# A two-block transformer kernel: one compression product, the compressed branch and the weight loads change their places

### What is the reference?

```python
def second_block(x, ...):
    h = x
    mix = nsa_gmlp_mixer(rms_norm_2(h, norm_mix_pre), w_in, ...)
    h = h + rms_norm_2(mix, norm_mix_post)
    ffn = swiglu_ffn(rms_norm_2(h, norm_ffn_pre), w_gate_up, w_down)
    return h + rms_norm_2(ffn, norm_ffn_post)

def compress_tokens(t, pos_emb, w1, w2):          # keys and values of the compressed branch
    blocks = ...                                   # overlapping blocks of tokens
    return jax.nn.gelu((blocks + pos_emb).reshape(...) @ w1) @ w2

# in nsa_gmlp_mixer, per head:
p_c = masked_softmax(q kc^T + bias);  o_c = p_c vc     # compressed branch
p_s = masked_softmax(q kb^T + bias);  o_s = p_s vb     # selected branch
p_w = masked_softmax(q kw^T + bias);  o_w = p_w vw     # window branch
o = gate0 * o_c + gate1 * o_s + gate2 * o_w
gm = gelu(u) * (w_s @ layer_norm(gelu(v)) + b_s)       # gated MLP
return concat([o, gm]) @ w_out
```

### What does the change do?

The fourth part of the compression product moves behind the last transpose of the selected branch, right in front of that branch's last key transposes and y product. The compressed branch's transposes ("hid_t") come one step later, its second product ("cmpkv") behind the third window score and its gate, and its scores ("cs") behind the first window transposes. On the SyncE queue the first two items are issued two load groups earlier and wait for other events; items 2 to 4 go ahead of the second half of the first output product's weights; the small constants stay in a function of their own; items 5 and 6 go in front of the stores of h and no longer wait for the gather that reads h back.

```diff
 OWN_REST = [
-    ("qt", "win", 0), ("to", "slc", 1), ("ln_b",), ("qt", "win", 1), ("hidden", 3), ("to", "slc", 2), ("qt", "win", 2), ("to", "slc", 3), ("qt", "win", 3),
-    ("oo", "slc"), ("hid_t",), ("so", "win", 0), ("so", "win", 1), ("coef", "win", 0), ("cmpkv",), ("so", "win", 2), ("coef", "win", 1), ("cs",),
-    ("sv",), ("to", "win", 0), ("so", "win", 3), ("mt", 0), ("coef", "win", 2), ("to", "win", 1), ("coef", "win", 3), ("cs_b",), ("out2", 0),
+    ("qt", "win", 0), ("to", "slc", 1), ("ln_b",), ("qt", "win", 1), ("to", "slc", 2), ("qt", "win", 2), ("to", "slc", 3), ("hidden", 3), ("qt", "win", 3),
+    ("oo", "slc"), ("so", "win", 0), ("hid_t",), ("so", "win", 1), ("coef", "win", 0), ("so", "win", 2), ("coef", "win", 1), ("cmpkv",), ("to", "win", 0),
+    ("cs",), ("sv",), ("so", "win", 3), ("mt", 0), ("coef", "win", 2), ("to", "win", 1), ("coef", "win", 3), ("cs_b",), ("out2", 0),
     ("to", "win", 2), ("ct",), ("to", "win", 3), ("co",), ("oo", "win"), ("xm",), ("gains",),
...
             def load_first_items():

-                sp.wait_ge(sc_out, nth["S", "swa", 3, 1] + 1)
+                sp.wait_ge(sc_in, nth["Z", 3, 2] + 1)
+                sp.wait_ge(tr_in, nth["qt", "swa", 3] + 1)
                 load_item(0)
                 load_item(1)

             def load_other_items():

+                sp.wait_ge(sc_out, nth["S", "swa", 3, 1] + 1)
                 sp.wait_ge(o_in, nth["OP", "swa", 1] + 1)
                 for i in range(2, EARLY_SLOTS - 2):
                     load_item(i)
+
+            def load_own_smalls():
+
                 sp.dma_start(fold[:, :], c["fold"]).then_inc(s_own_in, 16)
...
             def load_next_items():

                 sp.wait_ge(xt_lo, nth["xt", "out1", 3, 1] + 1)
-                sp.wait_ge(s_chunk, 16)
                 for i in range(EARLY_SLOTS - 2, EARLY_SLOTS):
                     load_item(i)
...
-                index["out1", 1, 0]: [load_x_again, load_gain, load_small2],
-                index["in2", 0, 0]: [load_first_items],
-                index["in2", 0, 1]: [load_other_items],
-                index["in2", 1, 0]: [lambda: store_h(0), lambda: store_h(1)],
-                index["in2", 1, 1]: [load_next_items, load_own_bias],
+                index["out1", 0, 1]: [load_first_items],
+                index["out1", 1, 0]: [load_x_again, load_gain, load_other_items, load_small2],
+                index["in2", 0, 1]: [load_own_smalls],
+                index["in2", 1, 0]: [load_next_items, lambda: store_h(0), lambda: store_h(1)],
+                index["in2", 1, 1]: [load_own_bias],
```

### Where does the old version spend its time?

How to read it: one execution, slowest core, us unless ns; L and a number is a source line. 1 busy time by engine, 2 the same in 40 slices (tenths; PEclk the granted TensorE clock), 3 DMA queues, 4 the chain that set the end, 5 groups by cost and what they waited for, 6 DMA issues and landing times.

```text
span 496.6 us, 7307 instructions; the slowest of 8 cores (491.0 to 496.6 us)
## 1 busy us (share of the span) xinstructions
PE 470.0 (95%) x2724; PEld 338.4 (68%) x2724; DVE 231.6 (47%) x521; ACT 214.1 (43%) x453; POOL 180.7 (36%) x221
## 2 busy tenths in 40 slices
PE   7999989999999999998998999999999978999995
PEld 6869767778776777776676788898678654433331
DVE  1677835353255248998544555151346664200001
ACT  3744335354264348537656723238522752210010
POOL 3869752565332324448222147545130220000000
PEclk9989998999999999999999999999999987999999
DMA  7833689222220202020220468977999999999992
GB/s 215 244 103 115 111 221 235 55 101 84 86 85 1 86 0 86 1 86 5 81 84 1 133 139 311 362 255 247 293 321 279 317 310 341 344 359 311 335 341 121
DMA packets 38095, 89.47 MB, mean 180 GB/s; under 512 B 9077, under 2 KB 19866, under 8 KB 32684
## 3 DMA queue, kind: packets, MB, share of 16 engines
q1 hardware_dynamic: 37236, 86.82, 55.9%
q10 hardware_dynamic: 600, 1.39, 1.1%
q0 software_dynamic: 224, 0.79, 0.5%
HBM read 86.58 MB, written 4.50 MB: 183 GB/s over the span
## 4 chain that ended last, share of the span: by engine, by line
PE 71%; DMA 11%; DVE 8%; ACT 5%; issue 3%; SPq 1%; DVEq 0%; ACTq 0%
PE psum L1293 40%; PE psum L1779 6%; DMA own_weights<-in_own_weights_dram 5%; PE psum L1476 3%; PE psum L1446 3%; PE psum L1495 2%; DMA RAW<-in_w_in_dram 2%; PE psum L1549 2%; PE psum L1520 2%; DMA decay_scratch<-fox_c 2%; PE psum L1742 2%; PE psum L1588 1%; ACT prob L1959 1%; PE psum L1616 1%; DMA fox_c<-decay_scratch 1%
## 5 line engine op out<-in xcount | busy, mean ns | idle before, releaser
L1293 PE MATMUL psum<-WR,XT 128*128 128x512 f32 (+2 forms) x1140 | 270.5, 384 | 1.5 <-POOL WR L2603 1.2
L1293 PEld LDWEIGHTS psum<-WR,XT 128*128 128x128 f32 x1140 | 199.4, 190 | 36.0 <-POOL WR L2603 2.1
L2603 POOL TENSOR_TENSOR WR<-RAW,WR 128x256 fp32r<-128x256 f32 (+2 forms) x192 | 147.0, 793 | 169.6 <-ACT WR L1843 169.6
L1843 ACT ACTIVATE WR<-RAW 128x512 fp32r<-128x512 f32 (+2 forms) x96 | 54.6, 587 | 43.7 <-DMA RAW<-in_w_in_dram 13.5
L2637 POOL TENSOR_TENSOR own_st<-own_st,st 128x1 f32<-128x1 f32 (+1 forms) x5 | 2.9, 579 | 118.1 <-DVE own_st L2214 91.4
L1959 ACT ACTIVATE prob<-prob,st 128x256 f32<-128x256 f32 (+3 forms) x48 | 25.2, 526 | 33.2 <-DVE st L2379 24.2
L1779 PE MATMUL psum<-own_weights,X 128*64 128x512 f32 (+1 forms) x192 | 38.8, 559 | 0.1
L2637 POOL TENSOR_TENSOR st<-st 128x8 f32<-128x8 f32 (+1 forms) x14 | 23.7, 1696 | 22.9 <-DVE st L2301 19.6
L1779 PEld LDWEIGHTS psum<-own_weights,X 128*64 128x64 f32 x192 | 13.4, 137 | 22.8 <-issue 22.5
L1495 PE MATMUL psum<-ident_sb,prob 128*128 128x128 f32 x108 | 18.2, 285 | 4.4 <-ACT prob L1959 2.0
L1495 PEld LDWEIGHTS psum<-ident_sb,prob 128*128 128x128 f32 x108 | 12.6, 143 | 12.5 <-issue 4.2
(11 more groups left out here) (290 smaller groups left out, 654.3 us busy)
## 6 DMA issues: line engine op xcount, KB each, us to landing
own_weights<-in_own_weights_dram SPq DMA_DIRECT2D x41, 1024.0 KB, 13.5
RAW<-in_w_in_dram SPq DMA_DIRECT2D x7, 1024.0 KB, 6.1
RAW<-in_w_in_dram SPq DMA_DIRECT2D x13, 512.0 KB, 5.7
own_weights<-in_own_weights_dram SPq DMA_DIRECT2D x8, 768.0 KB, 15.8
RAW<-in_w_out_dram SPq DMA_DIRECT2D x4, 1024.0 KB, 6.6
RAW<-in_w_in_dram SPq DMA_DIRECT2D x4, 768.0 KB, 13.3
x_T_raw<-in_x_T_dram SPq DMA_DIRECT2D x8, 256.0 KB, 8.9
x_and_h<-in_x_dram SPq DMA_DIRECT2D x1, 2048.0 KB, 10.5
```

The costliest lines, as they stand in the source:

```text
L1293: last = pe.matmul(outp, stationary(x), moving(y), start=start and n == 0, stop=stop and n == 2)
L1843: act.activation(WR[:, s % RING, 0, 0:w], RAW[:, g % 2, q, 0:w], ACT.Copy).then_inc(w_hi, 1)
L2603: last = pool.tensor_tensor(WR[:, s % RING, 1, lo:hi], RAW[:, g % 2, q, lo:hi], WR[:, s % RING, 0, lo:hi].bitcast(F32), ALU.subtract)
```

### How fast was the old version?

| what | value |
|---|---|
| median of 3 runs | 500.29 us (499.29 to 503.63) |
| profiled execution | 498.37 us |
| span of its slowest core (core 3) | 496.6 us, mean granted clock 0.981 |
| spans of cores 0, 5, 7 | 495.1, 496.5, 496.4 us, clock 0.990, 0.993, 0.984 |
| TensorE busy | 470.0 us, 95% of the span |
| chain that ended last | PE 71%, DMA 11%, DVE 8%, ACT 5% |
| HBM traffic | 86.58 MB read, 4.50 MB written |

### What did the forecast say?

TensorE and the weight stream end together, so both must come earlier: 1 to 2 us counted for each, the smaller gain ruling, about 2 us. Forecast 498.3 us, range 494.8 to 501.3.

### Did it help?

The edit cost 2.0% of the run time.

The kernel became slower: 510.16 us against 499.61 us (medians of 10 runs each), ratio 1.0198 with a 95% interval of 1.0165 to 1.023. The spans of cores 2 to 7 were 501.4 to 508.6 us in the profile after; those of the eight cores before were 491.0 to 496.6 us.

What follows compares the result with a forecast made beforehand.

Steps and rivals of the forecast that it cites:

- items 0 to 4 move into time when the queue was idle: Weight stream: items 0 to 4 load earlier; with items 5 and 6, 2 MB, about 6 us, leaves the crowded stretch.
- a gain for the stream of the last items: End of the weight stream: it gains 4 us at most from the earlier loads, counted as 1 to 2 us.
- early items that delay the output product's weights: Output product: the strongest way to a loss, alongside selected-branch transposes waiting for ScalarE; 1 to 3 us lost, some 502 us.
- The filled gap in front of the y product: Selected branch on TensorE: the fourth compression part fills the 1.17 us gap, within TensorE's gain of 1 to 2 us.
- two gaps of the compressed branch shrink: Before its second product and scores: some of 0.84 and 0.93 us hidden, within TensorE's gain of 1 to 2 us.
- The clock: TensorE at half speed around 408 us: closer order may keep the clock up, about 2 us more back; even odds.
- the last 33 items can't start before the product in2 frees their places: End of the weight stream: held until 387 us, about 32.5 MB, 97 us, so not landed before some 485 us.

### Why was the prediction wrong?

I had predicted 498.3 us, a gain of about 2 us, and gave 0.05 to a loss of over 1%. The kernel took 510.16 us against 499.61 us.

- **The main cause: three weight items, 3.1 MB, now stand in the queue ahead of the second half of the first block's output weights, which TensorE needs soon after.** With them ahead these weights landed 30.3 us after the load of x, without them 20.9 us (means over the eight cores). So TensorE stood for 7.55 us (mean of cores 2 to 7). Then its clock was at half speed, and the next 60 products took 15.8 us in the mean instead of 13.9 us. Together that is 9.4 us, nearly the whole loss: on these cores the first compression part starts 10.1 us later than before, 395.2 us against 385.1 us. With items 2 to 6 put back, and items 0 and 1 early and the new order kept, the largest wait there was 0.90 us and the kernel took 502.0 and 505.6 us, beside 500.8 to 503.8 us of the kernel before on the same chip.
- **The step that failed: "items 0 to 4 move into time when the queue was idle".** It holds for items 0 and 1, issued near 240 us where the kernel before moves nothing (0 GB/s from 241 to 246 us on core 3). It doesn't hold for items 2 to 4: they are issued at 276 us, right behind the 2 MB of x and ahead of a load with a deadline. I had costed the earlier loads only as a gain for the stream of the last items. One sentence did name what came, early items that delay the output product's weights, but gave it 1 to 3 us without a sum; it measured 9.4 us. The sum was to be had before the run. At the 335 GB/s of the last items' stream, 3 items of 1.05 MB take 9.4 us. In the kernel before the weights landed 23.35 us after x on core 5, and TensorE waited 0.43 us for them there, so they were due 22.9 us after x. In the mean they landed at 20.9 us, a slack of 2.0 us: that leaves a wait of 7.4 us, and 7.4 us was the mean over the eight cores.
- **The held issue of the tiny position rows is a symptom.** These are four loads of 4 KB each in single words. Their issue on SyncE grew from 8.7 to 15.9 us and stands on the chain of waits, but with the items behind them and still ahead of the weights it was 8.8 us again, and the weights landed no earlier (31.1 us). With the rows and the other small loads moved behind the weights, the weights were issued 3.7 us after x and still landed only 24.3 us after it. What stood ahead of the weights set their landing, not when they were issued. The Trainium skill, "DMA: Bandwidth & Descriptors", section "Queues, rings and completion order", says that on each DMA engine descriptors are consumed in ring order; the trace agrees, by the 21.74 us that the weights, issued 3.1 us after x on core 4 in that last run, took to land behind x and the three items.
- **The filled gap in front of the y product: right, but worth nothing.** I had counted 1 to 2 us from closer steps: the fourth compression part fills the 1.17 us gap in front of the selected branch's y product, and two gaps of the compressed branch shrink. With the new order alone the y product came 0.75 us earlier (11.09 instead of 11.84 us behind the first compression part, on every core), but the output product began 25.3 us behind that part instead of 25.2 us. The next scores waited 0.47 us for the window keys just transposed, and the waits of 0.84 and 0.93 us that I hoped to hide were 0.87 and, on seven of the eight cores, 0.82 us.
- **The clock: the coin fell on the other side.** I gave even odds that the low clock near 408 us would go away. With the new order alone the first half of the output product took 4.98 to 6.46 us on all eight cores; before, it took 3.65 us on two of them and 5.05 to 6.51 us on six. In the mean that is 5.66 us against 5.09 us, a loss of 0.6 us. In the five other kernels profiled with the new order no core took less than 4.98 us either. The even odds rested on no sum, and why the clock stayed low is open.
- **What held: the last 33 items can't start before the product in2 frees their places.** They started at 392.08 us instead of 387.38 us on core 3, both times together with the first compression part, so TensorE's delay moved them too. From that part to the end it took 109.2 us in the mean of cores 2 to 7, and 109.0 us before: neither the 2 MB loaded earlier in front of them nor the new order won anything there.

### What carries over to other kernels?

Before a load is moved forward, find the next load behind it in the same queue that an engine needs, its deadline and its slack; here the bytes put ahead of it cost their full transfer time, 9.4 us, less a slack of 2.0 us. A long issue on the chain of waits needn't be the cause: exchange it with what stands ahead of it, and see whether the landing moves. When TensorE starves it may pay a second time, by the lower clock with which it starts again: here 1.9 us on top of 7.55 us.

### What did the runs show of the hardware?

- Four loads of 4 KB in single words took 8.7 us to issue, and 15.9 us with the three items ahead of them. Their group of small loads delayed the weights behind it by 6.0 us (30.3 us after x, and 24.3 us with the group moved behind); in the kernel after, core 4's DMA share from 295 to 300 us was 0.59 at 14 GB/s. The Trainium skill, "DMA: Bandwidth & Descriptors", section "Rules for kernel authors", says that a strided last dimension becomes one descriptor per element, and the position rows are read with such a stride; the trace agrees with it: of the 5824 packets that core 4 moved from 280 to 300 us, 5178 were under 512 bytes, and the four loads have 4096 elements.
- How many items stand ahead of a store matters as well: with five items (2 to 6) in front of the stores of h, five cores waited 1.6 to 5.4 us for the gather of h; with items 5 and 6 put back behind the gather and three left in front, none waited.
- TensorE's granted clock was 0.89 in the four us in which it stood still and 0.50 in the next four (core 3).
